# Experts of at most 64 rows: two up products per block, and folds that add and turn in one matmul

**Profile.** One profiled execution on the slowest core, in us unless ns is written; L12 is line 12 of the kernel. 1 busy time (PEld: TensorE's weight loads), 2 busy tenths in 40 slices (PEclk: granted clock), 3 DMA queues, 4 the chain that ended last, 5 costly groups with the idle time before them and its releaser, 6 DMA issues.

```text
span 1779.2 us, 21351 instructions
## 1 busy us (share of the span) xinstructions
PE 1695.2 (95%) x7542; PEld 1306.9 (73%) x7543; DVE 1375.4 (77%) x1171; ACT 1026.8 (58%) x823; POOL 36.7 (2%) x40
## 2 busy tenths in 40 slices
PE   5999899999999898999999999999899999999995
PEld 2587758887677766777877778887677777787773
DVE  5686868676786886888888966656488889888887
ACT  1375433433465335777767765454477777777772
POOL 1100010000100000000000000000000000000000
PEclk9999999999999998999999999999999999999998
DMA  9885459774685246999999976666499999999992
GB/s 358 306 319 180 154 180 333 279 260 142 245 295 172 97 175 243 384 377 339 369 329 342 386 285 214 212 213 234 138 371 394 335 378 385 336 370 359 341 379 84
DMA packets 210530, 502.24 MB, mean 282 GB/s; under 512 B 9137, under 2 KB 13409, under 8 KB 210481
## 3 DMA queue, kind: packets, MB, share of 16 engines
q1 hardware_dynamic: 208770, 496.15, 77.5%
q0 software_dynamic: 1712, 5.43, 1.0%
HBM read 500.50 MB, written 1.05 MB: 282 GB/s over the span
## 4 chain that ended last, share of the span: by engine, by line
PE 84%; DVE 9%; issue 4%; DMA 2%; ACT 1%; DVEq 0%; SPq 0%; ACTq 0%
PE ps L1426 20%; PE ps L1428 19%; PE ps L1427 19%; PE ps L1432 5%; PE ps L1433 5%; PE ps L1437 4%; DVE w_lo L1300 3%; PE ps L1880 2%; PE ps L1953 2%; PE ps L1871 2%; PE ps L1925 2%; DMA w_raw<-in_w_mod_mix_dram 1%; DVE gates L1095 1%; DMA w_raw<-in_w_in_dram 1%; PE ps L1488 1%
## 5 line engine op out<-in xcount | busy, mean ns | idle before, releaser
L1300 DVE TENSOR_TENSOR w_lo<-w_raw,w_hi 128x2048 fp32r<-128x2048 f32 x333 | 757.9, 2290 | 197.3 <-ACT w_hi L755 195.4
L755 ACT CAST w_hi<-w_raw 128x2048 fp32r<-128x2048 f32 x333 | 635.9, 1910 | 199.7 <-PE ps L1433 107.3
L1426 PE MATMUL ps<-w_hi,actT_hi 128*128 128x512 f32 (+1 forms) x1464 | 584.2, 399 | 31.7 <-issue 11.2
L1428 PE MATMUL ps<-w_hi,actT_lo 128*128 128x512 f32 (+1 forms) x1464 | 567.3, 387 | 0.0
L1427 PE MATMUL ps<-w_lo,actT_hi 128*128 128x512 f32 (+1 forms) x1464 | 566.8, 387 | 0.0
L1426 PEld LDWEIGHTS ps<-w_hi,actT_hi 128*128 128x128 f32 x1464 | 277.0, 189 | 103.4 <-issue 26.6
L1428 PEld LDWEIGHTS ps<-w_hi,actT_lo 128*128 128x128 f32 x1464 | 276.9, 189 | 57.6
L1427 PEld LDWEIGHTS ps<-w_lo,actT_hi 128*128 128x128 f32 x1464 | 277.5, 190 | 55.2 <-issue 3.3
L878 DVE TENSOR_TENSOR w_lo<-w_raw,w_hi 128x2048 fp32r<-128x2048 f32 x81 | 185.4, 2290 | 91.3 <-ACT w_hi L498 91.0
L498 ACT CAST w_hi<-w_raw 128x2048 fp32r<-128x2048 f32 x81 | 154.5, 1909 | 112.0 <-PE ps L1428 98.8
L1432 PE MATMUL ps<-w_hi,gT_hi 128*128 128x512 f32 x448 | 183.3, 409 | 4.7 <-issue 1.9
(11 more groups left out here) (249 smaller groups left out, 1283.9 us busy)
## 6 DMA issues: line engine op xcount, KB each, us to landing
w_raw<-in_exp_w_dram SPq DMA_DIRECT2D x336, 1024.0 KB, 5.9
w_raw<-in_ffn_w_dram SPq DMA_DIRECT2D x33, 1024.0 KB, 5.3
w_raw<-in_w_mod_mix_dram SPq DMA_DIRECT2D x24, 1024.0 KB, 9.2
w_raw<-in_w_mod_ffn_dram SPq DMA_DIRECT2D x24, 1024.0 KB, 5.7
w_raw<-in_w_gate_dram SPq DMA_DIRECT2D x24, 1024.0 KB, 6.8
w_raw<-in_w_in_dram SPq DMA_DIRECT2D x14, 1024.0 KB, 6.4
w_raw<-in_w_out_dram SPq DMA_DIRECT2D x8, 1024.0 KB, 5.1
w_raw<-in_w_branch_c_dram SPq DMA_DIRECT2D x4, 1024.0 KB, 5.0
```

Source lines behind the costliest of these rows:

```text
L755: nc.scalar.copy(w_hi[:, i % SPLIT, :], w_raw[:, i % RING, :]).then_inc(split_hi, 1)
L1300: TTn(w_lo[:, i % SPLIT, :], w_raw[:, i % RING, :], w_hi[:, i % SPLIT, :].bitcast(F32), ALU.subtract).then_inc(piece_used, 1)
L1426: MM(to, hi, w_h, start=first, stop=False)
L1428: return MM(to, lo, w_h, start=False, stop=last)
```

**Timings so far.**

- time, median of 3 runs: 1779.9 us (1777.9 to 1781.67)
- profiled execution, span: 1779.2 us (it is known by its span alone)
- TensorE busy: 1695.2 us (95%)
- VectorE busy: 1375.4 us (77%)
- ScalarE busy: 1026.8 us (58%)
- weights and other reads: 500.50 MB, mean 282 GB/s
- mean granted TensorE clock: 0.984

**Task.**

```python
def moe_swiglu(h, w_router, b_router, w1, w3, w2):     # 256 tokens, D = 1024, 8 experts of width 3584
    logits = (xf @ w_router) + b_router
    top_logit, top_idx = lax.top_k(logits, 2)
    top_w = jax.nn.softmax(top_logit, axis=-1)
    ...                                                # rows gathered by expert
    def expert_block(args):
        toks, e = args
        xb = xf[toks]
        return (jax.nn.silu(xb @ w1[e]) * (xb @ w3[e])) @ w2[e]
    ...                                                # weighted sum back to the tokens
```

**Modification.** For experts with at most 64 rows a path of its own is added on each engine (`few_expert`). The gathered rows are put beside each other in the second half of `actT_hi` (high in the first 64 columns, low in the next), so that the up products too are two matmuls per block. ScalarE copies the up result, with its two halves on partitions 0 to 63 and 64 to 127, to SBUF, and TensorE multiplies it by `both_halves`, a 128x64 matrix of two stacked identities, which adds the halves and transposes in one matmul: A's between the two B pieces, B's at the next panel's head. The SiLU and the gate then work on the turned 128x256 form, and there is no transpose after the gate. The copies that pack the rows are made for every expert's first block. In the path for 65 to 128 rows the branch inside each down piece goes away.

```diff
+        both_halves = sb("both_halves", [P, HALF_P], scope=ffn)
...
 # ScalarE, gathered_rows
+                        if b == 0:
+                            ins = A(actT_hi[:, :, P:P + HALF_P],
+                                    ps[:, first_bank:first_bank + 2, :].rearrange("p c (k q) -> p (c k) q", q=P)[:, :, 0:HALF_P], ACT.Copy)
...
 # ScalarE, few_expert
+                            def keep_both(to, held, last, done):
+                                act.wait_ge(split_used, done + (last + 1 + SPLIT))
+                                A(to[:, 0, :], bank(held), ACT.Copy).then_inc(fold_copied, 1)
+                            def silu_of(turned):
+                                act.wait_ge(gate_turned, turned)
+                                A(silu[:, 1, 0:2 * P], ps[:, FOLD_TURN, 0:2 * P], ACT.Silu).then_inc(silu_ready, 1)
+                            def gT_high(turned):
+                                act.wait_ge(gated_ready, turned)
+                                A(gT_hi[:, 0, :, 0:HALF_P], gated[:, 1, 0:2 * P].rearrange("p (c q) -> p c q", q=HALF_P),
+                                  ACT.Copy).then_inc(gT_hi_ready, 1)
...
+                            def panel(loads, done, at, turned, last):
+                                round_at(7, loads, done)
+                                gT_high(at)
+                                keep_both(silu, HW1, 5, done)
+                                round_at(8, loads, done)
+                                round_at(9, loads, done)
+                                silu_of(turned)
+                                keep_both(gated, HW3, 7, done)
+                                if last:
+                                    return
+                                for i in (10, 11, 12):
+                                    round_at(i, loads, done)
...
 # VectorE, gathered_rows
+                        if b == 0:
+                            ins = nc.vector.tensor_copy(actT_hi[:, :, P + HALF_P:2 * P],
+                                                        ps[:, first_bank:first_bank + 2, :].rearrange("p c (k q) -> p (c k) q", q=P)[:, :, 0:HALF_P])
...
 # VectorE, few_expert
+                            def gate_of(turned):
+                                dve.wait_ge(silu_ready, turned)
+                                dve.wait_ge(gT_sent, turned)
+                                TTn(gated[:, 1, 0:2 * P], silu[:, 1, 0:2 * P], ps[:, FOLD_TURN, 2 * P:4 * P], ALU.mult).then_inc(gated_ready, 1)
+                            def gT_low(turned):
+                                dve.wait_ge(gT_hi_ready, turned)
+                                TTn(gT_hi[:, 0, :, HALF_P:P], gated[:, 1, 0:2 * P].rearrange("p (c q) -> p c q", q=HALF_P),
+                                    gT_hi[:, 0, :, 0:HALF_P].bitcast(F32), ALU.subtract).then_inc(gT_lo_ready, 1)
...
+                            def panel(done, at, last):
+                                gate_of(at)
+                                rest_at(7, done)
+                                gT_low(at)
+                                rest_at(8, done)
+                                rest_at(9, done)
+                                if last:
+                                    return
+                                for i in (10, 11, 12):
+                                    rest_at(i, done)
...
 # TensorE, down of the path for 65 to 128 rows and more
-                                if blocks == 1:
-                                    with pe.If(count > HALF_P):
-                                        for c in range(2):
-                                            for n in range(2):
-                                                MM(bank(n), gT_lo[:, 0, 2 * h + c, :], split_piece(i, c, n * BANK, D)[0], start=False, stop=False)
...
 # TensorE, few_expert
+                            def up(i, kind, h, done):
+                                pe.wait_ge(piece_used, done + (i + 1 + RING))
+                                for k in range(4 * h, 4 * h + 4):
+                                    ins = packed_product(bank({"A": HW1, "B": HW3}[kind]), actT_hi[:, k, P:2 * P], None,
+                                                         *split_piece(i, k % 4, 0, BANK), k == 0, k == KD - 1)
+                                ins.then_inc(split_used, 1)
...
+                            def fold_and_turn(m, copied):
+                                pe.wait_ge(fold_copied, copied)
+                                for c in range(BANK // P):
+                                    at = 2 * P * m + HALF_P * c
+                                    ins = MM(ps[:, FOLD_TURN, at:at + HALF_P], (silu, gated)[m][:, 0, c * P:(c + 1) * P], both_halves[:, :],
+                                             start=True, stop=True)
+                                ins.then_inc((gate_turned, gT_sent)[m], 1)
...
+                            def panel(done, at, copied):
+                                fold_and_turn(1, copied)
+                                up(4, "A", 0, done)
+                                up(5, "A", 1, done)
+                                up(6, "B", 0, done)
+                                fold_and_turn(0, copied + 1)
+                                up(7, "B", 1, done)
+                                gT_landed(at)
+                                down(8, 0, done)
+                                down(9, 1, done)
```

More of the change, by code:

```diff
@@ L184 @@
 FOLDS = 2 * len(EXPERT_PANELS)
+FOLD_TURN = 7
 LOGITS = 4
@@ L330, in trunk @@
         fold_copied, fold_added = sem("fold_copied"), sem("fold_added")
+        gate_turned = sem("gate_turned")
         gT_sent, gT_hi_ready, gT_lo_ready = sem("gT_sent"), sem("gT_hi_ready"), sem("gT_lo_ready")
@@ L740, in gathered_rows @@
                         act.wait_ge(gathered_hi[b], n)
-                        A(actT_hi[:, :, b * P:(b + 1) * P],
-                          ps[:, first_bank:first_bank + 2, :].rearrange("p c (k q) -> p (c k) q", q=P), ACT.Copy).then_inc(xg_hi_ready[b], 1)
+                        ins = A(actT_hi[:, :, b * P:(b + 1) * P],
+                          ps[:, first_bank:first_bank + 2, :].rearrange("p c (k q) -> p (c k) q", q=P), ACT.Copy)
+                        if b == 0:
+                            ins = A(actT_hi[:, :, P:P + HALF_P],
+                                    ps[:, first_bank:first_bank + 2, :].rearrange("p c (k q) -> p (c k) q", q=P)[:, :, 0:HALF_P], ACT.Copy)
+                        ins.then_inc(xg_hi_ready[b], 1)
                     gathered_rows(0, 1)
@@ L746, in _, with expert @@
                         count = act.value_load(counts_i[0:1, bass.ds(e, 1)], min_val=0, max_val=SEQ)
-                        def expert(blocks, packed=False, few=False):
+                        def expert(blocks, packed=False):
                             whole = 1 if packed else blocks
@@ L777, in gT_part @@
                                 for b in range(blocks):
-                                    n = HALF_P if few or b and packed else P
+                                    n = HALF_P if b and packed else P
                                     ins = A(gT_hi[:, b, :, 0:n], ps[:, HW1 + 2 * b, :].rearrange("p (c q) -> p c q", q=P)[:, :, 0:n], ACT.Copy)
@@ L854, in expert, with few_expert, round_at, places @@
                                 tail(True)
+                        def few_expert():
+                            def round_at(i, loads, done):
+                                act.wait_ge(raw_loaded[i % RING], loads + (moe_loads[i % RING] + (i // RING + 1) * 16))
+                                act.wait_ge(split_used, done + i + 1)
+                                nc.scalar.copy(w_hi[:, i % SPLIT, :], w_raw[:, i % RING, :]).then_inc(split_hi, 1)
+                            def keep_both(to, held, last, done):
[8 more added lines that the diff above has]
+                                  ACT.Copy).then_inc(gT_hi_ready, 1)
+                            def places():
+                                act.wait_ge(place_sent, e + 1)
+                                A(place[:, 0, :], ps[:, 0, 0:SEQ], ACT.Copy).then_inc(place_copied, 1)
+                                act.wait_ge(place_copied, e + 1)
+                                A(place[HALF_P:P, 0, :], ps[0:HALF_P, 0, 0:SEQ], ACT.Copy).then_inc(place_ready, 1)
+                            loads0, done0 = act.snap(e * EXPERT.landed[0]), act.snap(e * EXPERT.n_split + moe_splits)
+                            panel_0, turned_0 = act.snap(e * NP + moe_panels), act.snap(e * NP)
+                            act.sem_inc(xg_hi_ready[1], 1)
+                            round_at(3, loads0, done0)
+                            keep_both(silu, HW1, 1, done0)
+                            round_at(4, loads0, done0)
+                            places()
+                            round_at(5, loads0, done0)
+                            silu_of(turned_0 + 1)
+                            keep_both(gated, HW3, 3, done0)
+                            round_at(6, loads0, done0)
```

(125 more changed lines are left out.)

7 lines of the change are left out of this document (3 added, 4 removed).

**After the run.** The kernel now needs 0.58% less time.

The changed kernel takes 1770.9 us (1764.28 to 1772.52, four runs) against 1779.7: a ratio of 0.9942, 95% interval 0.9924 to 0.9959. It is faster by 9 us where 34 were forecast.

A forecast was written before the change was run, and what follows sets the result against it. Experts of at most 64 rows were taken as bound by VectorE (about 110 us) and the stream (108), 113 with waits; five times 7 us gives 1780 - 35 - 1 = 1744. Predicted 1746 us, between 1728 and 1770.

The forecast's parts named there:

- TensorE's work falls, and VectorE is the next engine: Experts of at most 64 rows: TensorE falls to some 93 us, VectorE needs about 110, an expert takes 113 with waits.
- the weight stream as a floor of a whole expert: Weight loading in experts of at most 64 rows: at the best stretch's 408 GB/s, an expert's stream takes 108 us.
- The rival: TensorE, idle some 0.4 us per piece, gets the lower clock: panels 22 us, a third affected, about 1810 us; slower 0.09.
- the experts of 65 to 128 rows: Two experts lose the branch in their down pieces, gaining perhaps 2 us each.
- what the wider copies cost: At a change of expert, the wider gathered copies cost about 1 us more.

**Why the prediction was wrong: stops for code, and a stream that was already almost full.**

The forecast was 1746 us from a sum of 1744, with 1728 to 1770 as the range; 1770.9 came against 1779.7. The direction was right, the size was not: 9 us in place of 34. The main cause is that TensorE stands still for 8.7 to 10.8 us where three of the five experts of at most 64 rows begin, 28.4 us in all against 11.2 in the kernel before. The sum had no term for it.

**Right: TensorE's work falls, and VectorE is the next engine.** The step said that dropping 112 products per expert takes TensorE off the limit, that VectorE then needs about 14.6 us a panel (the six weight pieces of 512 hidden columns), and that an expert takes about 113 us. A panel took 14.2 us where nothing else held it, and with half of each weight piece loaded such an expert took 113.8 us in place of 121.8. The engines do what the rows promised.

**Wrong: the weight stream as a floor of a whole expert.** The step took 408 GB/s from the best stretch of 20 us and so 108 us for an expert's 44 MB, below the engines' 113. Held over panels, the stream gave 394 GB/s, which is 112 us for an expert and still below 113; the size alone is not what failed. At an expert's start, in its first 24 us, the stream moved 274 GB/s, because no more than six pieces have a slot, and what it did not move there it cannot make up. So it limits panel by panel: six pieces at 394 GB/s are 15.96 us, against 16.3 that TensorE set before. There were 2% between the old limit and the new one, and even 408 GB/s would have been 15.4 us, more than the 14.6 of the forecast. An expert runs at 14.2 us a panel only while the pieces that were loaded ahead last, two to three panels; then it waits for weights, which the trace shows as ScalarE waiting for the DMA 20 times in 240 us. The kernel with half of each piece loaded has 14.2 throughout, the kernel before with the same edit stays at 16.3. Undisturbed experts therefore gained 4.9 and 6.2 us, and 5.5 in a run where the sixth had no stop, in place of 7: over five experts, 7 to 8 us of the missing 25.

**Missing from the sum, and the main cause: TensorE's stops at the entry of the new path.** With 5.5 us each, five experts would have given 27.5. By the trace they gave 1.3 + 4.9 + 0.3 - 5.4 + 6.2 = 7.3, so 20 us went in the first, the fifth and the sixth. There TensorE stood 10.75, 8.68 and 8.95 us before the first product; the kernel before stood 5.71, 5.51 and nothing at the same places, 17 us less. The time from an expert's first subtraction to its second panel grew by 2.8, 2.5 and 8.4 us in these three, 13.7 together, and by about 0.1 each in the two that had no stop. Behind a stop TensorE also runs at the lower of its two levels for a while: ten matmuls came 0.43 us apart instead of 0.23 (1.2 GHz against 2.4), and the granted clock of the 20 us around them is 0.74.

That the place of the code decides is shown for two of the three. With the order of the paths in TensorE's program changed and nothing else, the stop before the sixth expert fell from 8.95 to 1.44 us and the expert from 125.4 to 114.5 us, and the one before the first from 10.75 to 2.57 us, while 10.73 us appeared before an expert whose path had been moved back. The stop of the fifth stayed (9.26). That TensorE is waiting for its code to be fetched is a conclusion: two packets of the instruction queue fall into the stop of 8.95 us, while rows and weights had been ready for 8 us. The step that failed is the sum itself: it priced what each path executes and nothing for getting there, although the kernel before already showed two stops of over 5 us.

The Trainium skill, "Runtime: NRT & Kernel Launch", section "Instruction fetch mechanics", says that a taken branch to code outside the pages held at the moment forces a fetch by DMA before the engine goes on. This case's trace agrees, with 8.95 us and two instruction packets. The Trainium skill gives, in the same section, 2048 instructions as what TensorE holds. That the loop's length against it decides is not borne out: with the longest path taken out (about 1500 instructions by the program's listing) the stops stayed and added up to 32.1 us, 1769.05 us in all; with never-taken code added to the kernel before (1830 to about 2180) none appeared, 1779.54 us.

**The rival came in small.** It said that TensorE, idle in each piece, would get the lower clock, so that a panel takes 22 us, and that a third of the 35 panels might meet this. In most panels it did not come: between 936.8 and 1011.3 us TensorE is idle in part (42.11 busy of 45.60 us in the later stretch) and the granted clock stays at 1.00. But in three experts the clock drops in the second panel (0.72 over 6 us from 1404 us), behind a wait of some 1.8 us for ScalarE's copy that the new fold needs, and these panels take 16.1 us in place of 14.6: 4.5 us together, the next part of the 20. It is no after-effect of the long stop: with the order of the paths changed, the sixth expert had no long stop and its second panel still took 16.1 us. In the third expert the same wait left the clock at 1.00; why is not shown.

**Wrong, small: the experts of 65 to 128 rows.** The branch that left their down pieces was put at 2 us each; they gained some 0.4 each.

**Not shown: what the wider copies cost.** The step said 1 us at a change of expert. The copies that pack the rows take 0.68 us on VectorE and 0.59 on ScalarE. The last interval of an expert of the new path grew by 1.4 us (16.63 to 18.06), but that of an expert of 65 to 128 rows, with the same copies, did not (18.05 to 17.93). So the 1.4 us are no measure of the copies.

Open: which paths are at hand when, and so which order would have no stop at all. Both orders tried left some. That the changed kernel would take about 1750 us if all five experts gained 5.5 us is worked out from the sums per expert (1770.9 - 20), not run.

**What to carry to other kernels.**

When a busy engine is relieved, the next limit must be priced over the stretch in which it has to keep up, here a panel of six pieces, and not over a whole that contains stretches where it stands still for want of slots: 44 MB per expert fit into 113 us, but at 394 GB/s panels that had become 13% shorter were only 2% shorter as soon as the slots were drained. A path chosen at run time costs more than the instructions in it: in a profile, look for idle time put down to "issue" at the entries of the existing paths (it was there, 5.7 us) and put that price into the range for each new entry: three of five had one of 8.7 to 10.8 us. And when a change alters the program's layout, compare both kernels with the paths in the same order before its work is judged: here 9 us in one layout, 23 us in another, most of the difference from the 8 us that the kernel before lost.

**What the runs showed of the hardware.**

The stop before the sixth expert is shorter when the stream is lighter. In the stop of 8.95 us the first instruction packet starts 4.5 us after TensorE's last matmul, with the stream at 103% of its engines' time; with half of each piece loaded it starts 2.2 us after, and the stop is 6.55 us. But the stream's load alone does not set a stop's length: the one of 10.75 us had the stream at 28%.

Code that is never taken cost nothing (1779.54 against 1779.89 us), while the same code in another order cost 8 us in the kernel before (1788.25 against 1780.12). In the changed kernel the medians differ by 6 the other way (1765.24 against 1770.93), which the spread of the runs does not make clear.

A wait of 1.78 us at the end of an expert's first panel was followed by a lower granted clock in the sixth expert (0.72 over the next 6 us) and by none in the third (1.00).
